# Half of the first shift row summed on VectorE, its bias added by a one-row product, and the loads and later modulation steps reordered

**Profile.** How to read it: one execution, slowest core, us unless ns; L and a number is a source line. 1 busy time by engine, 2 the same in 40 slices (tenths; PEclk the granted TensorE clock), 3 DMA queues, 4 the chain that set the end, 5 groups by cost and what they waited for, 6 DMA issues and landing times. The chain is left out here.

```text
span 3365.4 us, 35225 instructions
## 1 busy us (share of the span) xinstructions
PE 3012.6 (90%) x11968; PEld 1988.2 (59%) x11968; DVE 2430.1 (72%) x4830; ACT 1392.1 (41%) x2332; POOL 713.0 (21%) x583
## 2 busy tenths in 40 slices
PE   7999988887788777777789999999899999969999
PEld 4676633333333333333357898777788888857777
DVE  4888678777777777777759765555789888964665
ACT  2344222222222222222234333444588888853764
POOL 0000144444444444444410000000121222100000
PEclk9998989999988999999899999999999999989999
DMA  7423499999999999999962111343899999931112
GB/s 295 138 76 101 178 374 415 417 408 420 418 407 421 421 408 417 417 419 409 418 256 82 59 56 45 101 170 108 322 363 375 373 369 375 371 125 63 57 45 76
DMA packets 163767, 905.93 MB, mean 269 GB/s; under 512 B 27137, under 2 KB 27649, under 8 KB 71810
## 3 DMA queue, kind: packets, MB, share of 16 engines
q0 software_dynamic: 84000, 549.52, 39.8%
q1 hardware_dynamic: 79586, 354.11, 28.8%
HBM read 896.71 MB, written 31.99 MB: 276 GB/s over the span
## 5 line engine op out<-in xcount | busy, mean ns | idle before, releaser
L256 PE MATMUL peer_acc<-peer_uv,peer_diag 128*128 128x512 f32 x1952 | 959.3, 643 | 257.0 <-ACT peer_diag L308 254.6
L256 PEld LDWEIGHTS peer_acc<-peer_uv,peer_diag 128*128 128x128 f32 x1952 | 389.4, 205 | 806.2 <-issue 459.6
L435 DVE CUSTOM_DVE_ANT_0 peer_uv<-peer_uv,firsts_h 128x1024 f32<-128x1024 f32 x512 | 626.8, 1226 | 321.0 <-DMA peer_uv<-in_peer_uv,peer_experts 319.6
L213 POOL DMA_INDIRECT peer_uv<-in_peer_uv,peer_experts x512 | 590.2, 1153 | 1117.3 <-PE peer_acc L256 684.6
L3146 DVE TENSOR_TENSOR slotted_low<-slotted_raw,slotted_high 128x2048 fp32r<-128x2048 f32 x192 | 434.2, 2288 | 64.3 <-ACT slotted_high L3091 64.1
L3091 ACT ACTIVATE slotted_high<-slotted_raw 128x2048 fp32r<-128x2048 f32 x192 | 365.7, 1920 | 58.4 <-PE slotted_h L3044 47.8
L308 ACT ACTIVATE peer_diag<-all_consts,peer_weights 128x128 f32<-128x128 f32 x512 | 165.1, 390 | 313.6 <-DVE peer_weights L416 305.6
L299 ACT ACTIVATE peer_act_in<-peer_act_in 128x4 f32<-128x4 f32 (+2 forms) x131 | 26.8, 205 | 628.5 <-DVE peer_act_in L435 628.5
L3044 PE MATMUL slotted_h<-slotted_high,slotted_xT_high 128*128 128x512 f32 x512 | 203.1, 397 | 0.6 <-DVE slotted_xT_low L3153 0.6
L3044 PE MATMUL slotted_h<-slotted_high,slotted_xT_low 128*128 128x512 f32 x512 | 200.2, 391 | 0.0
L3044 PE MATMUL slotted_h<-slotted_low,slotted_xT_high 128*128 128x512 f32 x512 | 199.6, 390 | 0.0
(11 more groups left out here) (786 smaller groups left out, 5694.2 us busy)
## 6 DMA issues: line engine op xcount, KB each, us to landing
slotted_raw<-in_moe_w SPq DMA_DIRECT2D x192, 1024.0 KB, 7.3
mixers_raw<-in_w_in SPq DMA_DIRECT2D x56, 512.0 KB, 3.3
firsts_ada_raw<-in_w_ada_later SPq DMA_DIRECT2D x64, 256.0 KB, 2.7
third_raw<-in_w_in SPq DMA_DIRECT2D x30, 512.0 KB, 3.3
firsts_raw<-in_w_in SPq DMA_DIRECT2D x28, 512.0 KB, 3.5
firsts_ada_first<-in_w_ada_first SPq DMA_DIRECT2D x8, 1024.0 KB, 18.0
peer_uv<-in_peer_uv,peer_experts POOLq DMA_INDIRECT x512, 11.3
ffn_w_raw<-in_peer_wq SPq DMA_DIRECT2D x10, 512.0 KB, 8.4
```

The costliest lines, as they stand in the source:

```text
L213: pool.indirect_dma_start(uv[:, n % R, :, :].rearrange("p a d -> p (a d)"), None, A["peer_uv"], bass.IndirectOffsetOnAxis(ap=experts[:, si ...
L256: mm = nc.tensor.matmul(acc[t % 2][j][:, :], diag[:, n % 4, :], uv[:, n % R, 1, j * BANK:(j + 1) * BANK], start=(n == first), stop=(m == E ...
L435: nc.vector.tensor_tensor_reduce(uv[:, n % R, 0, :], uv[:, n % R, 0, :], h2[:, t, :], 1.0, 0.0, ALU.mult, ALU.add, act_in[:, side, i:i + 1 ...
```

**Timings so far.**

| | before |
|---|---|
| time, median of 3 runs | 3365.44 us (3362.11 to 3369.93) |
| the profiled execution's own time | 3367.17 us |
| its span in the profile | 3365.4 us |
| TensorE matmul busy | 3012.6 us (90%) |
| VectorE busy | 2430.1 us (72%) |
| ScalarE busy | 1392.1 us (41%) |
| DMA | 905.93 MB, mean 269 GB/s |

**Task.**

```python
def first_block(x, c, norm1_w, norm2_w, w_ada, b_ada, w_in, ...):
    mod = jax.nn.silu(c) @ w_ada + b_ada          # c is one row of 1024, w_ada 1024 x 6144
    shift1, scale1, gate1, shift2, scale2, gate2 = [m[:, None, :] for m in jnp.split(mod, 6, axis=-1)]
    h = rms_norm(x, norm1_w) * (1.0 + scale1) + shift1
    proj = h @ w_in
    ...
    x = x + gate1 * (y_mix @ w_out)
    h2 = rms_norm(x, norm2_w) * (1.0 + scale2) + shift2
    x = x + gate2 * peer_ffn(h2, peer_wq, peer_subkeys, peer_u, peer_v)
```

**Change tried.** Piece j = 2 (the first half of shift1) is summed on VectorE over its eight slices, and one product with the ones square adds up the partitions. The bias of the pieces j < 4 is no longer loaded as a broadcast of 1 MB and added on VectorE, but loaded as one row and added by a product of one row of ones with that row, into the same bank. Of the constants the two squares that are used first are loaded early, the rest later. In the program order, VectorE makes the rows (`b10 c b2`) before it goes on with piece j = 4, ScalarE prepares `c` before the first weight half, and SyncE issues the first projection weights behind the modulation's first loads.

```diff
@@ -525,6 +525,7 @@
         acc_first, acc_last = arena.at(152 * KB + 128, "acc_first", [P, 2, BANK]), arena.at(0, "acc_last", [P, 2, BANK])
         ada_raw, tsq = arena.at(164 * KB + 128, "ada_raw", [P, 2, BANK]), arena.at(168 * KB + 128, "tsq", [P, 4, P])
         norm_row = arena.at(170 * KB + 128, "norm_row", [P, D])
+        bias_row = arena.at(156 * KB + 128, "bias_row", [P, 2 * D])
         w1_at = {2: 136, 3: 144, 0: 152, 1: 160}
         w1 = {kp: (arena.at(a * KB, f"w1_high{kp}", [P, 2, BANK], F32R), arena.at((a + 4) * KB, f"w1_low{kp}", [P, 2, BANK], F32R))
               for kp, a in w1_at.items()}
@@ -598,6 +599,8 @@
         c_ready, ada_done, ada_used, ada_out, gate2_out = (st.sem(n) for n in ("c_ready", "ada_done", "ada_used", "ada_out",
                                                                                "gate2_out"))
         ada_chain, eps_ready = st.sem("ada_chain"), st.sem("eps_ready")
+        square_in, bias_in, shift_used = st.sem("square_in"), st.sem("bias_in"), st.sem("shift_used")
+        SQUARE = 2 * P
         FIRST = 32
 
         def ada_key(q):
@@ -605,6 +608,9 @@
 
         def ada_acc(j):
             return (acc_first if j < 4 + FIRST // 8 else acc_last)[:, j % 2, :]
+
+        def tile_of_bias(j):
+            return slice(COLS[j], COLS[j] + BANK)
 
         def mod_row(j):
             half = slice(BANK * (j % 2), BANK * (j % 2) + BANK)
@@ -619,13 +625,13 @@
                 j, kh = divmod(n, 2)
                 sp_queue.dma_start(ada_first[:, n], A["w_ada_first"][j, kh]).then_inc(ada1_in[n], 16)
                 if n == 0:
+                    sp_queue.dma_start(C["all"][:, 0:SQUARE], A["consts"][:, 0:SQUARE]).then_inc(square_in, 16)
+                    sp_queue.dma_start(bias_row[0:1, :], A["b_ada"][:, 0:2 * D]).then_inc(bias_in, 16)
                     sp_queue.dma_start(norm_row[:, :], A["norm1_w"].broadcast_to([P, D])).then_inc(rows_in, 16)
-                    sp_queue.dma_start(mod1[:, :, :], A["b_ada"][:, 0:2 * D].rearrange("o (a n) -> o a n", a=2)
-                                       .broadcast_to([P, 2, D])).then_inc(rows_in, 16)
                 if 1 <= n <= 4:
                     sp_queue.dma_start(x[:, n - 1, :], A["x"][tile(n - 1), :]).then_inc(x_in[n - 1], 16)
-            sp_queue.dma_start(C["all"], A["consts"]).then_inc(consts_in, 16)
             yield -60.0
+            sp_queue.dma_start(C["all"][:, SQUARE:], A["consts"][:, SQUARE:]).then_inc(consts_in, 16)
             for dst, name in ((cw[:, :, :], "conv_w_col"), (cb[:, :], "conv_b_col"), (cgain[:, :], "conv_norm_col"),
                               (qk_gain[:, :], "qk_norm_cols")):
                 sp_queue.dma_start(dst, A[name]).then_inc(small_in, 16)
@@ -655,12 +661,20 @@
             for j in range(4):
                 if j >= 2:
                     pe.wait_ge(ada_out, j - 1)
-                for k in range(KD):
-                    if k % 4 == 0:
-                        pe.wait_ge(ada1_in[2 * j + k // 4], 16)
-                    mm = nc.tensor.matmul(side[j % 2][:, :], c_col[:, k:k + 1].broadcast_to([P, P]),
-                                          ada_first[:, 2 * j + k // 4, k % 4, :], start=(k == 0), stop=(k == KD - 1))
-                mm.then_inc(ada_done, 1)
+                if j == 2:
+                    pe.wait_ge(shift_used, KD)
+                    nc.tensor.matmul(side[0][:, :], C["ones"], ada_acc(2), start=True, stop=False)
+                else:
+                    for k in range(KD):
+                        if k % 4 == 0:
+                            pe.wait_ge(ada1_in[2 * j + k // 4], 16)
+                        nc.tensor.matmul(side[j % 2][:, :], c_col[:, k:k + 1].broadcast_to([P, P]),
+                                         ada_first[:, 2 * j + k // 4, k % 4, :], start=(k == 0), stop=False)
+                if j == 0:
+                    pe.wait_ge(square_in, 16)
+                    pe.wait_ge(bias_in, 16)
+                nc.tensor.matmul(side[j % 2][:, :], C["ones"][0:1, :], bias_row[0:1, tile_of_bias(j)], start=False, stop=True)\
+                  .then_inc(ada_done, 1)
             for j in range(4, N_ADA):
                 yield ada_key(8 * (j - 3) - 1) + 1.5
                 if j == 4:
@@ -678,7 +692,8 @@
             for j in range(N_ADA):
                 if j < 4:
                     yield -190.0
-                    dve.wait_ge(rows_in, 32)
+                    if j == 0:
+                        dve.wait_ge(rows_in, 16)
                 else:
                     for k in range(KD):
                         q = 8 * (j - 4) + k
@@ -698,7 +713,12 @@
                     dve.wait_ge(mod_in, 64)
                 dve.wait_ge(ada_done, j + 1)
                 dst, bank = mod_row(j), side[j % 2][:, :]
-                if j < 2 or j in (6, 7):
+                if j < 2:
+                    nc.vector.scalar_tensor_tensor(dst, bank, 1.0, norm_row[:, BANK * j:BANK * j + BANK], ALU.add, ALU.mult)\
+                      .then_inc(ada_out, 1)
+                elif j < 4:
+                    nc.vector.tensor_copy(dst, bank).then_inc(ada_out, 1)
+                elif j in (6, 7):
                     if j == 6:
                         dve.wait_ge(norm2_in, 16)
                     chain(nc.vector.scalar_tensor_tensor(dst, bank, 1.0, dst, ALU.add, ALU.add))
@@ -707,6 +727,17 @@
                 else:
                     nc.vector.tensor_tensor(dst, bank, dst, ALU.add).then_inc(ada_out, 1)
                 if j == 1:
+                    dve.wait_ge(c_ready, 1)
+                    for k in range(KD):
+                        if k % 4 == 0:
+                            dve.wait_ge(ada1_in[4 + k // 4], 16)
+                        part = ada_first[:, 4 + k // 4, k % 4, :]
+                        if k == 0:
+                            ins = nc.vector.tensor_scalar(ada_acc(2), part, c_col[:, 0:1], None, ALU.mult)
+                        else:
+                            dve.wait_ge(shift_used, k)
+                            ins = nc.vector.scalar_tensor_tensor(ada_acc(2), part, c_col[:, k:k + 1], ada_acc(2), ALU.mult, ALU.add)
+                        ins.then_inc(shift_used, 1)
                     dve.wait_ge(rooted, 1)
                     chain(nc.vector.reciprocal(sums[:, :], sums[:, :]))
                     dve.wait_ge(ada_out, 2)
@@ -767,8 +798,6 @@
             for n in range(2 * NT):
                 t, half = divmod(n, 2)
                 yield row_key(t, 6) + 0.5 * half
-                if n == 0:
-                    pe.wait_ge(consts_in, 16)
                 pe.wait_ge(rows_normed, t + 1)
                 for b in range(4):
                     tr = nc.tensor.transpose(all_banks[n][:, tile(b)], hn[:, t, tile(4 * half + b)], C["ident"])
@@ -829,6 +858,7 @@
                 wh, wl = (b[:, p % 2, 0:size].rearrange("p (k n) -> p k n", k=piece["kb"]) for b in (high, low))
                 if p == 0:
                     pe.wait_ge(h_low, 2 * NT)
+                    pe.wait_ge(consts_in, 16)
                 if name == "out":
                     kp = KP[m]
                     if m == 0:
@@ -4203,20 +4233,20 @@
...
 FIRST_ORDER = {
     "sync": (
-        "b a c2 a c4 b c b c b c a c5 b c3 b c5 b c3 b c2 b c3 b c3 b c3 b c b3 c b4 c b2 c b c b3 c b c b2 c3 b "
+        "a b3 c2 a c6 b c a c5 b c3 b c5 b c3 b c2 b c3 b c3 b c3 b c b3 c b4 c b2 c b c b3 c b c b2 c3 b "
         "c2 a c4 b c2 b2 c2 b c b c7 b c b3 "),
     "tensor": (
-        "a b8 c2 a c22 a c21 e2 a c4 d e2 c e2 c2 e2 c e c e c e4 c e2 c e2 c e2 c a e2 c2 e2 c8 d c5 d c5 d c7 d "
+        "a b8 c18 a c14 a c13 e2 a c4 d e2 c e2 c2 e2 c e c e c e4 c e2 c e2 c e2 c a e2 c2 e2 c8 d c5 d c5 d c7 d "
         "c19 d2 c8 d2 c16 d c7 d c3 d c8 d c4 a c7 d2 c6 d2 c2 g f c7 g f c g c f c f g c2 f c f c f g c g c g f "
         "c f c g f c g c g f c2 f c f c g c g c f c f g f c2 g c2 g c g c2 f c g c2 f c g f c g c2 f c f c f g c2 "
         "g f c f g c f c g c2 g c g f c f2 g a g c g f c f c f g c g c2 f g f c2 f g c g c f g c f c f g c g c g "
         "f c3 f c g f c g c g c f a c f g f g d g f2 g f g f g a f g d2 g c11 d c d c43 h c h c8 h2 i2 h2 i h2 "),
     "scalar": (
-        "b a9 b c b c b2 c b c b c f2 c b f12 b f2 c f8 b e c2 b2 e c b c e c b c b2 c e2 b c b c2 b c e b c b c "
+        "a b a8 b c b c b2 c b c b c f2 c b f12 b f2 c f8 b e c2 b2 e c b c e c b c b2 c e2 b c b c2 b c e b c b c "
         "b h b g h c g b g2 h2 c g2 h2 b g2 h2 g2 e b h2 e g2 h b h g2 h b h g2 h2 g2 h2 g2 b h2 g2 h2 g2 b d h2 "
         "g2 h d h e b g2 d h d h g e d g h d h d g e b d2 g h2 e5 b e2 b5 i16 j2 i2 j i "),
     "vector": (
-        "a c a4 b2 a2 b3 a b2 a b a b2 a b2 a5 c a2 c a2 c a5 c a c a5 c a d a2 e f4 c f2 a f a f3 a f2 a f2 a f3 "
+        "a5 b10 c b2 a3 c a4 c a4 c a5 c a3 c a5 c a3 d a2 e f4 c f2 a f a f3 a f2 a f2 a f3 "
         "a f3 a f c f2 a f2 c f a f a f c a f c f a f3 c f3 c f3 c f2 c f2 a f c a f2 c f4 e f c f a f2 c e f2 c "
```

**Forecast.** One serial program sets the end, the change acting in its first 55 us: +1 to +4 us at the fourth row, -2 to -2.5 behind it, about +0.5 us in 3365. Forecast 3366 us, between 3359 and 3373.

**After the run.**

| | before | after |
|---|---|---|
| time, median | 3363.64 us (3357.19 to 3369.93, 8 runs) | 3375.51 us (3372.38 to 3378.06, 8 runs) |
| the profiled execution's own time, its span | 3367.17 us, 3365.4 us | 3377.58 us, 3375.8 us |
| first projection product | 55.20 us | 58.81 us |
| first MAX8 of the selection behind the first projections | 124.6 us | 139.8 us |

A forecast was written before the change was run, and what follows sets the result against it.

The forecast's parts named there:

- the seven displaced steps: Seven modulation steps, about 5.7 us busy, that VectorE no longer interleaves before the first projection product, moved where VectorE has room.
- the strongest to the other side: Clock falls in the wait, displaced modulation steps hold up TensorE in the projections: about 3373 us; chance of slower 0.16.
- The fourth row: Last row of the first modulation on TensorE: ready at 42 us, 1 us later, up to +4 with a lower clock.
- The wait itself: TensorE idle for VectorE's eight-step sum before making the fourth row: about 6.5 us.
- up to 3: Extra cost if the idle time before the fourth row lowers TensorE's clock: up to 3 us more.
- The rows behind it: From the fourth row to the first projection product, shifts, splits and waits: 12.2 us instead of 14.2, 2 us won.
- TensorE's wait of 0.54 us for the fifth row: Behind the first projection product, TensorE no longer waits for the fifth row: perhaps half a microsecond won.
- the earlier arrival of the first weights: Less is loaded ahead, so the second modulation row is out at about 25.5 us, before 26.62, despite two added bias products.
- The sum put right: Whole forecast: +1 to +4 us at the fourth row, -2 to -2.5 behind it, about +0.5 us in 3365.

**Why the prediction was wrong.**

The main cause of the 11.9 us: the later modulation steps, the scaled sums that VectorE makes over weight slices for the pieces behind the fourth row, start 14.6 us later (58.62 instead of 44.02 us), 9.2 us of it by the new program order and 5.4 by the late fourth row. The modulation is made in pieces, numbered j. TensorE needs the sum of piece j = 6 at the same place of its program as before; its products for j = 4 and 5 were moved back, by 16 and 8 projection steps, and for j = 5 that was not enough. The loads of the projection weights, which stand behind the steps' loads in SyncE's program, came later too. TensorE stands still for 9.4 us between 84 and 107 us, where it had waited 0.6, and runs at a lower clock behind the waits (0.89 instead of 1.00 from 80 to 110 us). The stretch from the first projection product to the first MAX8 of the selection grew from 69.4 to 81.0 us. With the old orders put back the kernel was 5.9 us behind before instead of 11.9; the new orders alone, on the old code, made it 5.9 us slower (0.09 to 0.28%), although the first product came 4.2 us sooner.

- **The step that failed** was that the seven displaced steps move into a stretch where VectorE has room. VectorE had room and it did not matter: the steps are paced by their loads, 2.13 us a step for 0.75 us of computing, before and after alike. Their weights have two buffers (slots), so no more than two loads are under way, and one takes 2.8 us to land (median). The Trainium skill ("DMA: Bandwidth & Descriptors", "Anatomy of one DMA — SWDGE (gpsimd) path") gives a transfer on GpSimd's path a fixed cost of about 2.0 us whatever its size. The transfers here are issued by SyncE, for which that fit is not made; their 2.8 us for 256 KB are near it, as moving the bytes at the 421 GB/s seen elsewhere in the trace would take 0.6 us (an estimate). With four slots 24 steps took 43.7 instead of 51.1 us, and the kernel was 5.6 us behind before instead of 11.9, with the order of the engines untouched. Four slots also bring the projection weights sooner (ScalarE's longest wait for them fell from 11.5 to 9.4 us), and no run separates the two. The trace does in part: of the 9.4 us, 4.7 are for the sum of j = 5, and 4.7 come by way of one late projection weight.
- **The slack was there to be read.** Before, the last of the sums for piece j = 6 ended at 92.15 us and TensorE took it up at 92.36: a chain with 0.2 us of slack, which a delay of 14.6 us breaks, as TensorE itself was only 3.6 us late at the first projection product. The prediction looked at VectorE's load instead. It did name this way as the strongest to the other side, with 3373 us, and gave it too small a chance.
- **The fourth row** was forecast 1 us later, 4 us at a lowered clock; it was 5.4 us later (46.38 instead of 41.01). The wait itself came as forecast, 6.85 us for 6.5. But behind it the clock was at its lower level for most of the work: the two pieces took from 31.41 to 46.34 us, 14.9 us, where the one product with ones, the two bias products and the eight direct ones need about 10.2 at the full clock (1.0 + 2 x 1.05 + 7.1 from kernels and stretches that ran them at it). The term was 4.7 us, not "up to 3". With the sum taken back to TensorE the clock was 1.00 from 24 to 36 us and the row came at 40.84 us.
- **The rows behind it** were forecast at 12.2 us to the first product and took 12.4 (46.38 to 58.81): right. TensorE's wait of 0.54 us for the fifth row is gone, as forecast. Right, too, was the earlier arrival of the first weights: the second row came out 2.0 us sooner, in spite of two bias products.
- **The sum put right:** +3.6 us at the first product, +8.8 us of waits (9.4 less 0.6), and 2.8 us more until the first MAX8, which fits the lower clock behind the waits but was not measured apart: 15.2 us there, in single traces. The medians differ by 11.9 us.
- **The VectorE sum** of the third row, with TensorE's wait for it, is the second part, and what it costs depends on the rest. With four slots, taking it out as well gave 3363.6 instead of 3368.0 us, which can't be told from before (ratio 1.0005, 0.9996 to 1.0014). With two slots it gave 1.7 us (10.2 instead of 11.9 behind before), which the intervals don't tell from nothing. With the old orders it gave nothing (3368.6 and 3368.3 us), although the first product came 4.5 us sooner; its lead was down to 1.1 us at the start of the retrieval.
- **What stays open:** what makes the remaining 6 us with the old orders, once the VectorE sum is out too. In that trace the fourth row is 3.05 us later than before; TensorE starts 1.0 us later (9.77 instead of 8.77 us) and makes four bias products of 1.1 us, and the first MAX8 is 4.8 us later. The bias products and the loads were not taken apart, and neither were the four order strings: that it is VectorE's and not another engine's new order is read from the trace, not shown by a run. With the new orders, four slots and the sum back on TensorE the kernel has the same bias products and moved loads and can't be told from before; what they cost either depends on the order or is made up by what the new orders gain in the head (4.2 us at the first product on the old code). Single traces also don't settle the last few microseconds: the kernel without the VectorE sum was 7.2 us behind at the first MAX8, and 10.2 us behind by the medians.

**What to carry to other kernels.**

Before steps are moved to "where the engine has room", ask what paces them: if an engine computes for a third of the time that a step takes, something else paces its steps, here their loads, and the start of the chain counts, not the engine's load. Then look up who takes the chain's result, and how long before it is needed it was ready; here 0.2 us, in a program whose order doesn't give way. A wait made on TensorE is to be priced with the work behind it at a lower clock too (here 4.7 us on top of 6.85), and a gain at the head of a stage isn't one until the next stage starts sooner.

**What the runs showed of the hardware that was not expected.**

One wait of 6.85 us on TensorE, right behind full work, brought the granted clock to 0.54 from 30 to 42 us, half of it being 1.2 instead of 2.4 GHz; behind a wait of 4.69 us the next modulation product took 2.05 us instead of 1.02 (before, at 76.42 us). The Trainium skill names the gate behind it ("TensorE: Matmul & The Clock Gate", Part 1): "the default state is throttled, and activity releases the throttle." Both figures agree with that.

And the granted clock of a stretch is no evidence at the start of an execution. In the kernel before, both of these stretches show a clock of 1.00, but the first has 4 matmuls in 3.23 us and the second 10 of the same kind in 3.94:

```profile
8.00:12.00 4.00, 3.23 (x4) 1.51 (x5) 0.00 (x0) 0.00 (x0) 0.00 (x0) 1.00 1.01 403
...
20.00:24.00 4.00, 3.94 (x10) 1.63 (x9) 0.53 (x1) 1.15 (x2) 0.00 (x0) 1.00 1.01 414
```
